# GpSimd forms a quarter of each V tile's remainder; three raw buffers, two pairs of gated h

## The edit

From tile 8 on, VectorE forms only the first three quarters of a tile's remainder, and GpSimd the last quarter (k from 12 to 15) in one instruction, after the first gather of its step. The last eight matmuls with `wl` of a tile's second half wait for GpSimd's part where they begin to use it (e of 4 and up). The raw tiles of V rotate over three buffers, the third one (`wraw3`) in the room of the last four of eight `hg` rows; `hg` keeps two pairs instead of four after the first group. A tile is loaded once the remainder of the tile three before is formed. SyncE's loop over the groups is written out, as is ScalarE's.

```diff
+        wraw3 = at("wraw3", [P, KT, P], F32, HG + 4 * ROWD)
+        y_sp = at("y_sp", [P, D], F32, HG + 4 * ROWD + TILE)
...
+        VQ, VQ0 = 3 * KT // 4, 8
...
+        def raw_v(n):
+            return (wraw[:, 0], wraw[:, 1], wraw3[:])[n % 3]
+
+        def hg_pair(g, q):
+            return hg[:, 2 * q:2 * q + 2] if g == 0 else hg[:, 2 * (q % 2):2 * (q % 2) + 2]
... # SyncE
-            def v_tile_in(g, m):
-                sp.wait_ge(dlo, g * EG + (A_V + m - 1 - D0))
-                tile(vs[g, m] if isinstance(g, int) else vs[bass.ds(g, 1), m].rearrange("o p k c -> (o p) k c"), m % 2)
+            def v_load(n):
+                load(raw_v(n), vs[n // EG, n % EG], v_in[n % 3])
+
+            def v_tile_in(n):
+                sp.wait_ge(dlo, n - 2)
+                if n - 3 >= VQ0:
+                    sp.wait_ge(vq_lo, n - 2 - VQ0)
+                v_load(n)
...
+            for n in range(4, NG * EG):
+                v_tile_in(n)
+                g, m = n // EG, n % EG
+                if g == 0 and m in (6, 7):
+                    used(1, m - 6)
+                    h_pair(1, m - 4)
+                elif g and m in (2, 3) and g + 1 < NG:
+                    used(g, m)
+                    h_pair(g + 1, m - 2)
+                elif g and m in (6, 7) and g + 1 < NG:
+                    used(g + 1, m - 6)
+                    h_pair(g + 1, m - 4)
+                elif m in (4, 5) and g and g + 1 < NG:
+                    used(g, m - 2)
+                    g_pair(g + 1, m - 2)
+                elif m in (0, 1) and g and g + 1 < NG:
+                    used(g, m)
+                    g_pair(g + 1, m)
... # GpSimd
-            for s in range(ALL):
+
+            def slot_in(s):
                 v_gather(s)
                 if s + HB < ALL:
                     h_gather(s + HB)
+
+            def last_quarter(n):
+
+                pool.wait_ge(whi, A_V + n + 1)
+                pool.wait_ge(mm, A_V + 2 * n - 2)
+                r = slice(VQ, KT)
+                nc.gpsimd.tensor_tensor(wl[:, n % 2, r], raw_v(n)[:, r], f(wh[:, n % 2, r]),
+                                        ALU.subtract).then_inc(vq_lo, 1)
+
+            for s in range(3):
+                slot_in(s)
+            for n in range(NG * EG - 2):
+                freed = [s + 3 for s in slots_at(n) if s + 3 < ALL]
+                for s in freed[:1]:
+                    slot_in(s)
+                if n + 2 >= VQ0:
+                    last_quarter(n + 2)
+                for s in freed[1:]:
+                    slot_in(s)
... # TensorE, before the matmuls with wl
+                        if d == 1 and e == EG // 2 and not (isinstance(g, int) and g == 0):
+                            pe.wait_ge(vq_lo, (g * EG + (u + 1 - VQ0)) + i * 2)
... # ScalarE
+            def v_hi(n):
+
+                a.wait_ge(v_in[n % 3], 16 * (n // 3 + 1))
+                if n >= 2:
+                    a.wait_ge(mm, A_V + 2 * n - 2)
+                go(wh[:, n % 2], raw_v(n), ACT.Copy).then_inc(whi, 1)
... # VectorE
-                C.inc(tt_(wl[:, n % 2], wraw[:, n % 2], f(wh[:, n % 2]), ALU.subtract), dlo)
+                r = slice(0, VQ if n >= VQ0 else KT)
+                C.inc(tt_(wl[:, n % 2, r], raw_v(n)[:, r], f(wh[:, n % 2, r]), ALU.subtract), dlo)
```

More of the change, by code:

```diff
@@ L282, in program @@
         assert M0 + 4 * ROW <= HG and HG + EG * ROWD <= M0 + 4 * ROW + 2 * HK * TH * 4
-        y_sp = at("y_sp", [P, D], F32, HG + EG * ROWD)
-        assert HG + EG * ROWD + D * 4 <= M1
+        wraw3 = at("wraw3", [P, KT, P], F32, HG + 4 * ROWD)
+        y_sp = at("y_sp", [P, D], F32, HG + 4 * ROWD + TILE)
+        assert HG + 4 * ROWD + TILE + D * 4 <= M1
         acc = at("acc", [P, KT, T], F32, M1)
@@ L368, in program @@
         sv_in = [sem(f"slot_v_in{b}") for b in range(3)]
+        v_in = [sem(f"v_tile_in{b}") for b in range(3)]
+        vq_lo = sem("v_last_quarter_lo")
+        VQ, VQ0 = 3 * KT // 4, 8
         PROD_AT, PROD_AT0 = (0, 2, 4, 5), (3, 4, 5, 6)
@@ L392, in program, with slots_at @@
         D0 = A_V
+        STEP0, STEPS = 3, (NG - 1) * EG - 4
+        def slots_at(n):
+            i = n - STEP0
+            return range(i * ALL // STEPS, (i + 1) * ALL // STEPS) if 0 <= i < STEPS else ()
         halves = [slice(h * TH, (h + 1) * TH) for h in range(2)]
@@ L548, in g_pair @@
             def g_pair(g, q):
-                a = g_rows[g] if isinstance(g, int) else g_rows[bass.ds(g, 1)].rearrange("o j e t -> (o j) e t")
-                load(gt[:, 2 * q:2 * q + 2], a[:, 2 * q:2 * q + 2], g_in[q])
+                load(gt[:, 2 * q:2 * q + 2], g_rows[g][:, 2 * q:2 * q + 2], g_in[q])
             def h_pair(g, q):
-                a = h_dense[g, q] if isinstance(g, int) else h_dense[bass.ds(g, 1), q].rearrange("o p u t -> (o p) u t")
-                load(hg[:, 2 * q:2 * q + 2], a, h_in[q])
-            def v_tile_in(g, m):
-                sp.wait_ge(dlo, g * EG + (A_V + m - 1 - D0))
-                tile(vs[g, m] if isinstance(g, int) else vs[bass.ds(g, 1), m].rearrange("o p k c -> (o p) k c"), m % 2)
+                load(hg_pair(g, q), h_dense[g, q], h_in[q])
+            def v_load(n):
[5 more added lines that the diff above has]
+                v_load(n)
             def used(g, q):
@@ L563, in _ @@
             sp.wait_ge(op_lo, n_op(4, NP - 2) + 1)
-            tile(vs[0, 0], 0)
+            v_load(0)
             sp.wait_ge(g_put, 16 * PUTS * PH)
@@ L581, in _ @@
             sp.wait_ge(op_lo, NOPS)
-            tile(vs[0, 1], 1)
+            v_load(1)
             sp.wait_ge(prod, NOPS)
@@ L585, in _ @@
                 acc_load(j)
[L586 to L622, removed]
+            sp.wait_ge(wp0_s, EG)
+            v_load(2)
+            for v in range(2):
+                sp.wait_ge(h_st[v], 32 * (NKEY // 4))
+            for q in range(2):
+                g_pair(1, q)
+                h_pair(1, q)
+            v_tile_in(3)
+            for q in range(2, 4):
+                g_pair(1, q)
@@ L1499, in _ @@
             a.wait_ge(prod, n_op(3, NP - 1) + 1)
-            hi(A_V, 0, None)
+            v_hi(0)
             for e in range(EG):
@@ L1506, in _ @@
                     a.wait_ge(prod, NOPS)
-                    hi(A_V + 1, 1, None)
+                    v_hi(1)
             pair_out(NP - 1)
@@ L1515, in v_rounds @@
                 for m in range(EG):
-                    hi(g * EG + (A_V + m + 2), m % 2, g * KT + (A_V + 2 * m + 2))
+                    v_hi(g * EG + m + 2)
                     if m in at:
@@ L1521, in _ @@
             v_rounds(1, 0)
-            with a.Fori(1, (NG - 2) // 2) as i:
-                for v in range(2):
-                    v_rounds(i * 2 + v, 1 - v)
+            for g in range(2, NG - 2):
+                v_rounds(g, 1 - g % 2)
             v_rounds(NG - 2, 1)
@@ L1529, in _ @@
                 if m + 2 < EG:
-                    hi(A_V + n + 2, m % 2, A_V + 2 * n + 2)
+                    v_hi(n + 2)
                 for k in (2 * m, 2 * m + 1):
@@ L2032, in v_lo_first @@
                 v_.wait_ge(whi, A_V + n + 1)
-                C.inc(tt_(wl[:, n], wraw[:, n], f(wh[:, n]), ALU.subtract), dlo)
+                C.inc(tt_(wl[:, n], raw_v(n), f(wh[:, n]), ALU.subtract), dlo)
             def w_products(g, q):
@@ L2040, in w_products @@
                 v_.wait_ge(w_s, g * (EG // 2) + q)
-                C.inc(tt_(wt[:], hg[:, e], gt[:, e], ALU.mult), wp_s)
+                C.inc(tt_(wt[:], hg_pair(g, q), gt[:, e], ALU.mult), wp_s)
             def w_lows(g, v, q):
@@ L2130, in _ @@
             v_lo_first(1)
[L2132 to L2136, removed]
             assert SLOTS < slots_at((NG - 2) * EG)[0]
```

## The program it belongs to

```python
def block(args):
    xb, idb, gb = args
    h = jax.nn.gelu(jnp.einsum('td,thkd->thk', xb, u_table[idb]), approximate=False)
    w = (gb * h).astype(xb.dtype)
    return jnp.einsum('thk,thkd->td', w, v_table[idb]).astype(xb.dtype)
```

## Baseline

| | |
|---|---|
| median of 3 runs | 3522.81 us (3520.78 to 3527.19) |
| profiled execution | 3519.2 us span |
| PE busy | 3420.7 us, 97% |
| DVE (VectorE) busy | 2794.7 us, 79% |
| ACT (ScalarE) busy | 1188.0 us, 34% |
| POOL (GpSimd) busy | 1971.0 us, 56% |
| granted TensorE clock, mean | 0.990 |
| HBM read and written | 269 GB/s over the span |

### One profiled run, no edit

The page is one execution under the profiler, slowest core; times in us unless marked ns, Lnnn a source line. Parts: engine busy times, 40 slices in busy tenths (PEclk is TensorE's granted clock), DMA queues, the critical chain, the costliest instruction groups (busy, mean ns, idle before and its releaser), DMA issues. The chain is left out here.

```text
span 3519.2 us, 62930 instructions
## 1 busy us (share of the span) xinstructions
PE 3420.7 (97%) x25376; PEld 3377.4 (96%) x25376; DVE 2794.7 (79%) x3531; ACT 1188.0 (34%) x1155; POOL 1971.0 (56%) x1166
## 2 busy tenths in 40 slices
PE   8999999998999999999999999999999999999996
PEld 8999999898999999999999999999999999999986
DVE  5876959624999777777777777777899899999987
ACT  3333332414222234444444444444222222232224
POOL 5453533445344577877877740000778777887741
PEclk9999999999999999999999999999999999999998
DMA  4222222653235678889989887777999999999982
GB/s 158 82 84 68 94 75 82 244 209 123 94 97 168 203 206 229 218 226 229 222 228 228 220 225 228 222 228 257 386 391 378 386 388 398 393 395 400 384 320 106
DMA packets 467695, 815.69 MB, mean 232 GB/s; under 512 B 76176, under 2 KB 373680, under 8 KB 399728
## 3 DMA queue, kind: packets, MB, share of 16 engines
q1 hardware_dynamic: 338016, 543.90, 46.8%
q0 software_dynamic: 85184, 201.75, 17.1%
q10 hardware_dynamic: 44368, 68.47, 5.3%
HBM read 740.91 MB, written 207.22 MB: 269 GB/s over the span
## 5 line engine op out<-in xcount | busy, mean ns | idle before, releaser
L640 POOL TENSOR_TENSOR wl<-wraw,wh 128x512 fp32r<-128x512 f32 x352 | 561.4, 1626 | 635.8 <-ACT wh L1169 627.9
L691 POOL DMA_INDIRECT g_scratch<-picks,g_col x384 | 629.5, 1639 | 186.0 <-issue 146.2
L1169 ACT ACTIVATE wh<-wraw 128x2048 fp32r<-128x2048 f32 x216 | 413.8, 1916 | 838.0 <-DMA wraw<-in_v_t 511.0
L1096 PE MATMUL ps<-Wh,wh 128*128 128x352 f32 x2032 | 659.0, 326 | 24.4 <-DVEq L2064 21.2
L1097 PE MATMUL ps<-Wl,wh 128*128 128x352 f32 x2032 | 656.1, 325 | 0.0
L1040 PE MATMUL ps<-xh,wl 128*128 128x272 f32 x1792 | 518.5, 289 | 0.0
L1040 PE MATMUL ps<-xl,wh 128*128 128x272 f32 x1792 | 515.5, 288 | 0.0
L1040 PE MATMUL ps<-xh,wh 128*128 128x272 f32 x1792 | 515.1, 287 | 0.3 <-DVE wl L1973 0.3
L732 PE MATMUL ps<-xh,wh 128*128 128x272 f32 x2304 | 488.3, 293 | 7.4 <-POOL xl L663 6.3
L677 POOL DMA_INDIRECT s_h<-h_scratch,s_hid x128 | 243.6, 1903 | 427.4 <-DMA h_scratch<-hb 388.7
L732 PE MATMUL ps<-xl,wh 128*128 128x272 f32 x2304 | 479.1, 289 | 0.0
(11 more groups left out here) (322 smaller groups left out, 6986.7 us busy)
## 6 DMA issues: line engine op xcount, KB each, us to landing
wraw<-in_u_t SPq DMA_DIRECT2D x128, 1024.0 KB
v_rows<-in_v_t SPq DMA_DIRECT2D x256, 512.0 KB
wraw<-in_v_t SPq DMA_DIRECT2D x128, 1024.0 KB
wraw<-in_w_in SPq DMA_DIRECT2D x40, 1024.0 KB
g_scratch<-zeros ACTq DMA_DIRECT2D x32, 704.0 KB, 6.5
h_scratch<-hb ACTq DMA_DIRECT2D x64, 352.0 KB
gt<-g_scratch SPq DMA_DIRECT2D x64, 352.0 KB
hg<-h_scratch SPq DMA_DIRECT2D x64, 352.0 KB
```

The costliest lines, as they stand in the source:

```text
L640: ins = nc.gpsimd.tensor_tensor(wl[:, u, part], wraw[:, u, part], f(wh[:, u, part]), ALU.subtract)
L691: nc.gpsimd.indirect_dma_start(g_elem, bass.IndirectOffsetOnAxis(ap=idx, axis=0), gate, None, compute_op=ALU.add).then_inc(g_put, 16)
L1096: mat(out, wh[:, u, d * EG + e], Wh[v][:, e], start=(begin and e == 0), stop=False)
L1169: go(wh[:, u], wraw[:, u], ACT.Copy).then_inc(whi, 1)
```

## Forecast, written ahead of the run

Four engines share one pace in V, so not much more than 23 us of TensorE's waits could be won. A loss of 0.25 us a tile over 120 tiles, +30 us, gave 3552 us, 8 in 10 between 3500 and 3615.

## Timing with the edit

The edit cost 1.6% of the run time.

The change takes 3584.82 us (3582.48 to 3584.93) against 3523.59 us before: ratio 1.0163, 95% interval 1.0149 to 1.0177, slower by 61 us. The profiled execution has a span of 3583.0 us.

What follows compares the result with a forecast made beforehand.

Steps and rivals of the forecast that it cites:

- the direction: For the whole kernel: slower, chance 0.60; faster 0.28, within 0.2% 0.12.
- The bound: In V four engines share one pace; much more than 23 us of TensorE's waits before its matmuls can't be won.
- The third raw buffer: In V it gives little: before the full subtractions VectorE idles only 0.2 us.
- GpSimd's subtraction would hold up VectorE: In V each GpSimd subtraction of 128x512 may cost VectorE up to 1.0 us by running beside it.
- the relief: A quarter of VectorE's 2.285 us subtraction removed: 0.57 us on each of 120 tiles.
- The path: In V gathers come later, VectorE waits for them, and its additions hold up TensorE.
- The size: A loss of 0.25 us a tile over 120 tiles of V, +30 us.
- VectorE's balance: If most subtractions collide, VectorE gets about 0.3 us more a tile, with 0.3 to 0.6 us a tile free.
- The GpSimd sum: GpSimd idles 105 us before 170 gathers, 0.9 us a tile, and must fit 1.3 us and the wait for VectorE.

## Afterwards

### Why the direction was right and the size wrong

The main cause: GpSimd had no room for the quarter. The kernel before, then the changed one, from 2600 to 3400 us (busy time of TensorE, its weight loads, VectorE, ScalarE and GpSimd, then the granted clock, DMA share, GB/s; below them GpSimd's gathers of single h elements):

```profile
2600.00:3400.00 800.00, 769.48 (x4710) 760.91 (x4709) 744.76 (x472) 226.28 (x148) 617.74 (x323) 0.99 0.98 387
...
L677 POOL DMA_INDIRECT s_h<-h_scratch,s_hid x95 | 181.8, 1913 | 28.9 <-issue 28.9
L677 POOL DMA_INDIRECT x_h<-h_scratch,x_hid x64 | 131.3, 2051 | 19.5 <-issue 19.5
```
```profile
2600.00:3400.00 800.00, 746.56 (x4452) 733.71 (x4451) 717.91 (x440) 213.49 (x140) 689.30 (x401) 0.97 0.95 365
...
L687 POOL DMA_INDIRECT s_h<-h_scratch,s_hid x97 | 153.2, 1580 | 29.6 <-issue 29.3 <-PE ps L1134 0.3
L687 POOL DMA_INDIRECT x_h<-h_scratch,x_hid x57 | 85.4, 1499 | 17.4 <-issue 16.5 <-PE ps L1134 0.9
```

In the kernel before GpSimd was busy 617.7 us, spent 86.5 us ahead of its gathers that nothing released (issue), and waited 96 us for VectorE to free a buffer; that is the whole 800 us, in which 99 tiles were made. Busy time and issue were (617.7 + 86.5) / 99 = 7.1 us a tile, against TensorE's 7.7 us. With the quarter it is busy 689.3 us, issue takes 75.3 and the wait 31.4 us, and 93 tiles were made: 8.2 us of busy time and issue a tile and 8.6 us in all. It sets the pace. One more gather on GpSimd in place of the quarter, with all arithmetic left on VectorE, also cost 90 us (3612.9 us), so lack of room is enough by itself. And with 184 small gathers taken off GpSimd the changed kernel stood at 1.0001 of the time before, where the same edit brought the old kernel to 0.9964. If the effects add, which no run tests, about 1.26 of the 1.63 points belong to the lacking room, and 0.37 (give or take 0.2) are left to the quarter where there is room.

A good part of GpSimd's 7.1 us is not work of its own. In the kernel before, of the 323 gathers from 2600 to 3400 us, 81 take under 1 us (0.95 in the mean). Of the 242 longer ones 241 end 0.7 to 0.9 us after the end of a VectorE operation on two SBUF inputs, and none of the short ones does. An estimate: beyond 0.95 us each, the long ones took 314 us, 3.2 us a tile. So the engine that lacked room lacked it in good part because VectorE's operations held its gathers, as far as their timing shows; what a kernel without that would gain no run shows.

Point by point:

- The bound. The prediction said that V runs on one pace of four engines and that not much more than the 23 us of TensorE's waits could be won. No run contradicts it, but none tries it with the quarter: no version with the quarter was faster than the kernel before. The most that was won is 13 us, by the kernel before without the 184 small gathers (3509.5 us).
- The third raw buffer would give little. Right: with the new buffers and load order alone the kernel took 0.9992 of the time before (0.9976 to 1.0007), though ScalarE's 452 us of waits for raw tiles vanished. Those waits ended before the copy was needed: in the kernel before TensorE waited only 3.0 us for it.
- GpSimd's subtraction would hold up VectorE by up to 1 us and use up the relief. Right in kind. In the mean it was smaller than forecast: VectorE's busy time rose by 23 us, 0.19 us a tile over 120 tiles, where 0.3 was forecast. Single operations were held up by more than the 1 us, up to 1.8 us. Its slot additions show it, in the changed kernel (min/median/max in ns):

```profile
L2145 DVE SCALAR_TENSOR_TENSOR y_sp<-gath,s_w,y_sp x127: 2335/2352/3764, 2490.7 to 3143.6; 128x2048 f32<-128x2048 f32 x127
L2145 DVE SCALAR_TENSOR_TENSOR y_x<-gath,x_w,y_x x63: 2337/2352/4112, 3157.2 to 3482.9; 128x2048 f32<-128x2048 f32 x63
```

  The maxima were 2355 and 2359 ns before, and the mean was 2.35 us again where GpSimd had one more gather and no arithmetic. VectorE's addition of a tile's results from PSUM has only one input in SBUF, and stayed at 0.88 us (876 ns, 880 before). The Trainium skill's page "SBUF — State Buffer" has the rule, under "Who interferes with whom": "A DVE instruction with two SBUF inputs contends with a GpSimd instruction that reads SBUF". By that rule, the trace agrees: the additions of two SBUF inputs stretched and the one from PSUM did not.
- The path. The prediction let later gathers hold up VectorE, and VectorE's additions hold up TensorE. That step missed: VectorE's waits for gathered rows of `y_sp` did rise, from 13.2 to 35.1 us between 2600 and 3400 us, but TensorE's waits on the additions fell from 21.2 to 1.0 us, and it waited 61.9 us for the quarter itself. The path is exchangeable, though: with the quarter put ahead of its step's gathers the wait for it was 6.1 us, that on the additions 60.3, and the time 3597 us. With one more gather and no quarter TensorE waited for VectorE's remainder and additions, as the forecast had it (54.3 and 20.8 us from 2600 to 3400 us). In these runs GpSimd's lack of time stayed, and the order of its queue only chose which of its products came late.
- The size. This step failed: the loss was put at 0.25 us a tile, and it measured 61 / 120 = 0.51 us. The forecast named GpSimd's lack of room, but no sum leads from it to the 0.25, which stands beside VectorE's balance of 0.3 us more against 0.3 to 0.6 us free. The GpSimd sum was begun (0.9 us of idle a tile, 1.3 us of work and a wait) and never finished. Its 0.9 is also low: the 105 us lie in a window of 106 tiles, so 1.0 us a tile. Finished from the rows of before, 7.1 and 1.3 us are 8.4 us a tile against 8.1, an estimate of 0.3 us a tile or some 40 us. With 1.5 us for the quarter as it ran they are 8.6 us, and the difference is 0.5 us. The run came to the same 8.6 in another way: gathers of single h elements shrank from 1.9 and 2.1 us to 1.6 and 1.5, so that GpSimd's busy time and issue were 8.2, and 0.3 us of waits for VectorE remained.
- The clock was left out of the sum. After a wait of 2.78 us for the quarter the granted clock stood at 0.50 (1.2 GHz) from 3064 to 3068 us. From 2600 to 3400 us its mean fell from 0.99 to 0.97. For the same 25376 matmuls TensorE was busy 28 us longer (3448.9 against 3420.7). An estimate: 2 in 100 of the 120 tiles' 1030 us puts some 20 of these down to the clock; the rest stays open. The ledger then closes to 3 us: 62 us of new waits, less the 23 us of idle time that vanished ahead of the first matmuls of a tile, and 28 us of busy time make 67 us, against 64 us between the two profiled executions.

### What to carry to other kernels

Before work moves to an engine that looks free, add up its time per turn of the loop, busy and issue together, and hold the sum against the pace; an engine that is "busy 80%" with gathers may have less than one operation's room. Idle time in which it waits for another engine is the slack, and here it was 1.0 us a tile. The sum is a guide and no more where an operation's time moves with another engine: with one more gather, of 1.78 us and 0.3 us of issue, in place of the quarter it gives 9.2 us a tile, and 8.9 were measured, as the small gathers shrank here too (to 1.6 and 1.7 us). And a subtraction of 128x512 taken off VectorE (0.57 us) and given to GpSimd (1.3 us) gave VectorE nothing, since GpSimd's arithmetic held up VectorE's operations on two SBUF inputs for longer than that: 0.76 us a tile, the 0.57 us and the 0.19 us by which VectorE's busy time rose.

### What the runs showed of the hardware

- A gather's issue on GpSimd takes from 0.94 to 2.84 us between two quarters of the changed kernel, which begin at 3051.44 and 3061.55 us. Three of the four gathers there take over 1 us, beside three operations of VectorE (start, duration):

```profile
3052.87 2.84 POOL L682 DMA_INDIRECT gath<-v_rows,s_ids  x1 [0.16 <-issue]
3056.02 1.34 POOL L687 DMA_INDIRECT s_h<-h_scratch,s_hid  x1 [0.30 <-issue]
...
3058.91 2.61 POOL L687 DMA_INDIRECT s_h<-h_scratch,s_hid  x1 [0.30 <-issue]
```
```profile
3051.62 3.25 DVE L2145 SCALAR_TENSOR_TENSOR y_sp<-gath,s_w,y_sp 128x2048 f32<-128x2048 f32 x1 [0.21 <-DVEq L2102]
3054.80 1.75 DVE L2127 TENSOR_TENSOR wl<-wraw,wh 128x1536 fp32r<-128x1536 f32 x1
...
3058.36 2.35 DVE L2145 SCALAR_TENSOR_TENSOR y_sp<-gath,s_w,y_sp 128x2048 f32<-128x2048 f32 x1 [0.21 <-DVEq L2102]
```

  The gathers end at 3055.71, 3057.36 and 3061.52 us, each 0.81 to 0.84 us after one of these operations (3054.87, 3056.55 and 3060.71 us). With the 241 of 242 counted above, this says that VectorE's operations on two SBUF inputs hold up the gathers. The gathers didn't hold up VectorE: with 120 more of them its slot additions stayed at 2351 ns in the mean, 2409 at most. GpSimd's arithmetic does lengthen them, by up to 1.4 us (2352 to 3764 ns) or 1.8 us (to 4112).
- Nor is the hold-up between arithmetic one-sided: with GpSimd's queue emptied of the small gathers its quarter took 2561 ns in the median, from 1302, and VectorE's 704-element products next to it took 1.58 us in place of 0.89. One such quarter begins at 2799.88 us, within a slot addition that ends at 2801.29, and ends 1.15 us after it; the product that VectorE began at 2801.22 us takes 1.97 us.
